# Gate and up weights of an expert in one 8 MB transfer, and the output in five stores

### Which function is being tuned?

```python
def hierarchical_moe(h, w_grp, b_grp, w_exp, b_exp, w_gate_up, w_down):
    ...
    y = jnp.zeros((N, D), jnp.float32)
    for g in range(N_GROUPS):
        sl = slice(g * EXPERTS_PER_GROUP, (g + 1) * EXPERTS_PER_GROUP)
        gu = jnp.einsum('nd,edf->nef', xt, w_gate_up[sl])     # 2048 x 1024 per expert: 8 MB
        gate, up = jnp.split(gu, 2, axis=-1)
        act = jax.nn.silu(gate) * up * combine[:, sl, None].astype(gu.dtype)
        y = y + jnp.einsum('nef,efd->nd', act, w_down[sl])    # 512 x 2048 per expert: 4 MB
    return y.reshape(B, T, D).astype(h.dtype)

    # in reference(), for the layer
    h = rmsnorm(x, norm_ffn[l])
    x = x + hierarchical_moe(h, w_grp[l], b_grp[l], w_exp[l], b_exp[l], w_gate_up[l], w_down[l])
```

### What was edited?

The four gate/up slots of an expert become one request of 8 MB, with 64 KB runs per partition, which waits until slot 3 has been read. A partition now holds 16 consecutive rows of the gate/up weights in place of two times 8, and the copies that order the rows of x and the gain follow that order. The last expert's gate/up come as one transfer of 4 MB and two of 2 MB. The output is stored in five pieces, three from SyncE's queue and two from ScalarE's, and two of the eight sums change places.

```diff
-    sums = [[(1, 0, px[1][:]), (0, 1, pj[1][:, 512:1024]), (0, 2, px[2][:]), (0, 3, px[3][:])],
-            [(0, 0, pj[1][:, 0:512]), (1, 1, pj[0][:, 0:512]), (1, 2, pj[0][:, 512:1024]), (1, 3, px[0][:])]]
+    sums = [[(0, 0, px[1][:]), (0, 1, pj[1][:, 512:1024]), (0, 2, px[2][:]), (0, 3, px[3][:])],
+            [(1, 0, pj[1][:, 0:512]), (1, 1, pj[0][:, 0:512]), (1, 2, pj[0][:, 512:1024]), (1, 3, px[0][:])]]
+    ov = out[0].rearrange("(a p) d -> p a d", p=P)
+
+    def store(e, nov, tt, c, n):
+
+        e.wait_ge(S("summed"), (nov + NE) * 8 + 4 * tt + c + n)
+        e.dma_start(ov[:, tt, c * 512:(c + n) * 512], x_sb[:, tt, c * 512:(c + n) * 512]).then_inc(S("out_done"), 16)
...
         def weight_runs(e, pair):
 
             if pair < 2:
-                return gexp_w[bass.ds(e, 1), pair * 1024:(pair + 1) * 1024, :].rearrange("e (p k) c -> p (e k c)", k=8)
+                return gexp_w[bass.ds(e, 1), :, :].rearrange("e (p k) c -> p (e k c)", k=16)[:, pair * 8192:(pair + 1) * 8192]
             return down_w[bass.ds(e, 1), :, :].rearrange("e (p k) c -> p (e k c)", k=4)
...
-        def expert(e, n, pairs=range(3)):
-
-            for pair in pairs:
-                if pair == 0:
-                    sp.wait_ge(S("used1"), n - 1)
-                elif pair == 1:
-                    sp.wait_ge(S("used3"), n)
-                else:
-                    sp.wait_ge(S("down_done"), n)
-                expert_pair(e, pair)
+        def gate_up(e, n):
+
+            sp.wait_ge(S("used3"), n)
+            sp.dma_start(RING[:, 0:4, :].rearrange("p s c -> p (s c)"),
+                         gexp_w[bass.ds(e, 1), :, :].rearrange("e (p k) c -> p (e k c)", k=16)).then_inc(S("pair0"), 16)
+
+        def down(e, n):
+
+            sp.wait_ge(S("down_done"), n)
+            expert_pair(e, 2)
         for s_ in range(2):
             sp.wait_ge(S(f"used{s_}"), 1)
             expert_slot(2, s_)
         sp.wait_ge(S("used3"), 1)
         expert_slot(1, 3)
-        expert(1, 1, (2,))
-        expert(2, 2, (1, 2))
+        down(1, 1)
+        sp.wait_ge(S("used3"), 2)
+        sp.dma_start(RING[:, 2:4, :].rearrange("p s c -> p (s c)"), weight_runs(2, 1)).then_inc(S("pair0"), 16)
+        down(2, 2)
         with sp.Fori(3, NE - 1) as e:
-            expert(e, e)
-        expert(NE - 1, NE - 1, (0,))
+            gate_up(e, e)
+            down(e, e)
         sp.wait_ge(S("used3"), NE - 1)
-        expert_slot(NE - 1, 2)
+        sp.dma_start(RING[:, 0:2, :].rearrange("p s c -> p (s c)"), weight_runs(NE - 1, 0)).then_inc(S("pair0"), 16)
+        expert_slot(NE - 1, 2, None, "last_first")
         expert_slot(NE - 1, 3, None, "last_second")
...
-        sp.wait_ge(S("summed"), (nov + NE) * 8 + 5)
-        sp.dma_start(ov[:, 0, :], x_sb[:, 0, :]).then_inc(S("out_done"), 16)
-        for c in range(2):
-            sp.wait_ge(S("summed"), (nov + NE) * 8 + (6 + 2 * c))
-            sp.dma_start(ov[:, 1, c * 1024:(c + 1) * 1024], x_sb[:, 1, c * 1024:(c + 1) * 1024]).then_inc(S("out_done"), 16)
-        sp.wait_ge(S("out_done"), 48)
+        store(sp, nov, 0, 0, 2)
+        store(sp, nov, 1, 0, 2)
+        store(sp, nov, 1, 3, 1)
+        sp.wait_ge(S("out_done"), 80)
...
-        item_loop(act, item_act)
+        nov = item_loop(act, item_act)
+        store(act, nov, 0, 2, 2)
+        store(act, nov, 1, 2, 1)
...
                 elif s_ == 0:
-                    pe.wait_ge(S("pair0"), n * 16)
-                elif s_ == (3 if peeled == 1 else 2):
+                    pe.wait_ge(S("pair0"), (n + 1) * 16)
+                elif peeled is not None and s_ == (3 if peeled == 1 else 2):
                     pe.wait_ge(S("pair1"), (n + 2) * 16)
+                elif s_ == 2 and peeled is None:
+                    pe.wait_ge(S("last_first"), ((n + 1) >> 5) * 16 + 1)
                 elif s_ == 3 and peeled is None:
                     pe.wait_ge(S("last_second"), ((n + 1) >> 5) * 16 + 1)
```

More of the change, by code:

```diff
@@ L1505, in router_loads @@
             sp.dma_start(wro[:, :, NG:NROUTE], i_["w_exp"][0].rearrange("(k p) c -> p k c", p=P)).then_inc(S("router_in"), 16)
-            sp.dma_start(gfp[:].rearrange("p (q j) -> p q j", q=2), i_["norm_ffn"][0].rearrange("(q p j) -> p q j", q=2, j=8)).then_inc(S("router_in"), 16)
+            sp.dma_start(gfp[:], i_["norm_ffn"][0].rearrange("(p j) -> p j", j=16)).then_inc(S("router_in"), 16)
             sp.dma_start(brt[:, 0:NG], i_["b_grp"].broadcast_to([P, NG])).then_inc(S("router_in"), 16)
@@ L1611, in _ @@
                 eo = sp.value_load(NOV[0:1, bass.ds(n + 1, 1)], min_val=0, max_val=NE - 1)
-                expert(eo, n + NE)
-        ov = out[0].rearrange("(a p) d -> p a d", p=P)
-        sp.wait_ge(S("summed"), (nov + NE) * 8 + 5)
-        sp.dma_start(ov[:, 0, :], x_sb[:, 0, :]).then_inc(S("out_done"), 16)
-        for c in range(2):
-            sp.wait_ge(S("summed"), (nov + NE) * 8 + (6 + 2 * c))
-            sp.dma_start(ov[:, 1, c * 1024:(c + 1) * 1024], x_sb[:, 1, c * 1024:(c + 1) * 1024]).then_inc(S("out_done"), 16)
-        sp.wait_ge(S("out_done"), 48)
+                gate_up(eo, n + NE)
+                down(eo, n + NE)
+        store(sp, nov, 0, 0, 2)
+        store(sp, nov, 1, 0, 2)
+        store(sp, nov, 1, 3, 1)
+        sp.wait_ge(S("out_done"), 80)
         sp.wait_ge(S("gates_out0"), 16 * 6)
@@ L1652, in keep_rows @@
         def keep_rows(tt):
-            act.activation(h2[:, tt, :].rearrange("p (c j q) -> p c j q", c=2, j=8), x_sb[:, tt, :].rearrange("p (c q j) -> p c j q", c=2, j=8),
+            act.activation(h2[:, tt, :].rearrange("p (j q) -> p j q", j=16), x_sb[:, tt, :].rearrange("p (q j) -> p j q", j=16),
                            ACT.Copy, scale=stat[:, 8 + tt:9 + tt]).then_inc(S("n2_x"), 1)
@@ L1737, in choose_first_rows @@
                     mm = pe.matmul(pj[1][c * 32:(c + 1) * 32, 0:512], oh[:, tt, :],
-                                   x_sb[:, tt, c // 2 * 1024:(c // 2 + 1) * 1024].rearrange("p (q j) -> p q j", j=8)[:, :, c % 2 * 4:c % 2 * 4 + 4],
+                                   x_sb[:, tt, :].rearrange("p (q j) -> p q j", j=16)[:, :, c * 4:(c + 1) * 4],
                                    start=tt == 0, stop=tt == TT - 1)
@@ L1847, in turned_rows @@
                               gfp[:].rearrange("p (q j) -> p j q", q=4).unsqueeze(3).to_broadcast([P, 4, 4, 32]), ALU.mult).then_inc(S("xt_ready"), 1)
+        dve.memset(zr[:, 4:5], 0.0).then_inc(S("last_first"), 1)
         dve.memset(zr[:, 5:6], 0.0).then_inc(S("last_second"), 1)
```

### What does the profiler show before the change?

The page is one execution under the profiler, slowest core; times in us unless marked ns, Lnnn a source line. Parts: engine busy times, 40 slices in busy tenths (PEclk is TensorE's granted clock), DMA queues, the critical chain, the costliest instruction groups (busy, mean ns, idle before and its releaser), DMA issues.

```text
span 1678.0 us, 26211 instructions
## 1 busy us (share of the span) xinstructions
PE 1364.9 (81%) x10769; PEld 874.6 (52%) x10769; DVE 591.8 (35%) x1026; ACT 466.8 (28%) x800; POOL 606.8 (36%) x466
## 2 busy tenths in 40 slices
PE   8999999999999999998776776667576676667575
PEld 8998877788887788874322222222222222222222
DVE  1451345457647534115323232322323231322323
ACT  5443544543463466433100010101001010101000
POOL 6776987787897898850000000000000000000000
PEclk9999999999999999999889887989989887989988
DMA  9944554544455498949999999999999999999996
GB/s 319 241 155 148 200 176 164 176 163 151 151 188 188 131 317 312 350 183 406 422 435 430 432 434 430 434 429 434 429 434 430 433 432 431 435 428 435 429 434 286
DMA packets 98421, 546.81 MB, mean 326 GB/s; under 512 B 20100, under 2 KB 22712, under 8 KB 84408
## 3 DMA queue, kind: packets, MB, share of 16 engines
q1 hardware_dynamic: 98104, 545.93, 81.4%
q10 hardware_dynamic: 256, 0.03, 0.0%
HBM read 537.53 MB, written 8.39 MB: 325 GB/s over the span
## 4 chain that ended last, share of the span: by engine, by line
DMA 44%; PE 9%; DVE 1%; issue 1%; SPq 0%; DVEq 0%; ACT 0%
DMA ring<-in_w_down 44%; PE pj L1800 7%; PE px L1746 1%; DVE x_sb L1965 0%; PE pj L1728 0%; SPq L1523 0%; PE px L1753 0%; DVE h2t L685 0%; DVEq L1968 0%; DVE above L1896 0%; DVE tile__142 L1898 0%; DVE xt L1846 0%; DVE ohw L1949 0%; DVE pick L1920 0%; DVE sel L1921 0%
## 5 line engine op out<-in xcount | busy, mean ns | idle before, releaser
L457 POOL TENSOR_TENSOR wr<-ring,wr 128x512 fp32r<-128x512 f32 (+1 forms) x458 | 604.7, 1349 | 135.3 <-ACT wr L452 131.0
L1777 PE MATMUL px<-ring,xt 128*32 128x256 f32 x4000 | 318.1, 483 | 216.3 <-DMA ring<-in_w_gate_up 214.5
L493 PE MATMUL pj<-wr,hr 128*128 128x512 f32 x1920 | 452.7, 393 | 1.1 <-issue 0.8
L493 PEld LDWEIGHTS pj<-wr,hr 128*128 128x128 f32 x1920 | 355.9, 188 | 82.7 <-issue 7.8
L1777 PEld LDWEIGHTS px<-ring,xt 128*32 128x32 f32 x4000 | 149.7, 134 | 393.5 <-DMA ring<-in_w_gate_up 254.2
L452 ACT ACTIVATE wr<-ring 128x512 fp32r<-128x512 f32 (+1 forms) x464 | 276.6, 621 | 234.5 <-PE pj L493 167.7
L1670 ACT ACTIVATE sgm<-px 128x128 f32<-128x128 f32 x32 | 8.9, 277 | 593.5 <-PE px L1789 593.5
L1800 PE MATMUL pj<-ring,act_t 128*32 128x512 f32 x1024 | 125.3, 606 | 40.0 <-DMA ring<-in_w_down 40.0
L1951 DVE COPY gu<-px 128x256 f32<-128x256 f32 x32 | 13.6, 424 | 381.0 <-PE px L1777 381.0
L501 PE MATMUL pj<-hr,wr 128*128 128x256 f32 x1104 | 137.4, 284 | 3.6 <-ACT wr L452 2.0
L501 PEld LDWEIGHTS pj<-hr,wr 128*128 128x128 f32 x1104 | 133.4, 188 | 5.5 <-issue 2.4
(11 more groups left out here) (346 smaller groups left out, 925.5 us busy)
## 6 DMA issues: line engine op xcount, KB each, us to landing
ring<-in_w_gate_up SPq DMA_DIRECT2D x58, 4096.0 KB, 23.5
ring<-in_w_down SPq DMA_DIRECT2D x30, 4096.0 KB, 24.4
ring<-in_w_in SPq DMA_DIRECT2D x41, 2048.0 KB, 8.1
ring<-in_w_gate_up SPq DMA_DIRECT2D x9, 2048.0 KB, 11.7
ring<-in_w_out SPq DMA_DIRECT2D x8, 2048.0 KB, 10.3
ring<-in_w_branch SPq DMA_DIRECT2D x8, 1024.0 KB, 7.2
gsb<-gates_d SPq DMA_DIRECT2D x12, 512.0 KB, 6.6
ring<-in_w_down SPq DMA_DIRECT2D x3, 2048.0 KB, 15.2
```

The source lines that it names most:

```text
L457: e.tensor_tensor(half(lo), src, half(hi).bitcast(F32), ALU.subtract).then_inc(S(done), 1)
L493: mm = pe.matmul(bank[:, tt * 512:(tt + 1) * 512], a_(ah, tt), wu[wh], start=first and n == 0, stop=last and n == 2)
L1777: mm = pe.matmul(px[1][c * 32:(c + 1) * 32, 0:256], xt[:, j, s_ * 32:(s_ + 1) * 32], cols[:, :, c % 2 * 2:c % 2 * 2 + 2], start=s_ == 0 an ...
```

### What were the times without the change?

| | before |
|---|---|
| median of three runs | 1678.47 us |
| profiled execution, its own time | 1679.82 us |
| its span | 1678.0 us |
| PE busy | 1364.9 us (81%) |
| PEld busy | 874.6 us (52%) |
| DVE busy | 591.8 us (35%) |
| ACT busy | 466.8 us (28%) |
| POOL busy | 606.8 us (36%) |
| HBM read over the span | 537.53 MB |
| chain that ended last: DMA of the down weights | 44% of the span |
| DMA share in the last 20 of 40 slices | 9 tenths or more in nearly all |

### What did the forecast say?

Weight transfers were taken to pace the expert loop; 8.95 + 1.75 - 9.7 us up to 2.45 us, likely 1.5 us, in about 28 experts adds 42 us, less perhaps 2 us returned: 1718 us, range 1692 to 1745 us.

### Did it help?

| | before | after |
|---|---|---|
| median | 1678.12 us (4 runs) | 1742.55 us (1741.59 to 1745.82, 4 runs) |
| profiled execution, its own time | 1679.82 us | 1741.75 us |
| its span | 1678.0 us | 1739.8 us |
| PE busy | 1364.9 us (81%) | 1326.1 us (76%) |
| PEld busy | 874.6 us (52%) | 869.9 us (50%) |

A forecast was written before the change was run, and what follows sets the result against it.

The forecast's parts named there:

- the queue would run dry once per expert: Expert loop: the DMA queue is empty 1.0 to 2.45 us, likely 1.5 us, in each of about 28 experts; 42 us more.
- The matmuls: Gate/up matmuls after the full landing: 7.70 us at full clock plus 1.25 to 2.7 us after idleness, 8.95 to 10.4 us.
- the latency of the new request: Expert loop, from issuing the next gate/up request until it reaches data: estimated 1.75 us, from a 64 KB load's 1.9 us.
- The other way that was allowed for: Expert loop: TensorE holds full clock, 7.7 + 1.75 us fit within 9.7 us, queue never empties, 1674 us; chance of faster 0.13.
- The return of 2 us from stores and longer runs: Split output stores and longer weight-transfer runs: perhaps 2 us returned, since the queue was already full.

### Why was the prediction right in its direction and short in its sum?

The main cause: after the change, the request for the next 8 MB is issued only when the gate/up matmuls are done, and these now start only when all 8 MB have landed. By then the 4 MB of down weights, the only other work in the queue, are through: in one expert they landed at 1190.9 us and the request was issued at 1190.96 us, and over the loop the two lay within 0.9 us of each other. The new bytes landed 21.95 us after it, where 8 MB in a full queue take 19.4 us. The period of an expert rose from 29.14 to 31.37 us, and 28 experts times 2.23 us are 62 of the 64 us. Two runs show that it is the lateness and not the transfer. With three quarters of the gate/up matmuls left out, the same 8 MB request came 5.8 us before the down weights landed, and the kernel took 1673.7 us, 5.8 us less than before the change. With gate and up as two requests of 4 MB at the same late moment, it took 1732.6 us.

- That the queue would run dry once per expert, and the kernel become slower for it, held: between the two transfers there was on average 1.1 us without any packet under way. 1742.55 us lies in the stated range of 1692 to 1745 us, but near its top and 25 us above the stated likeliest time of 1718 us. That it lies inside owes something to luck: the upper end allowed for matmuls of 10.4 us, longer than they were on average, and that made up for a latency taken too short.
- The matmuls were put at 8.95 to 10.4 us, from 7.70 us at the full clock plus what a lower clock had cost pairs that followed a wait. Measured: 8.7 to 10.3 us, on average 9.25 us, with a granted clock of 0.73 to 0.84, that is, partly at 1.2 and partly at 2.4 GHz. The size was right. Keeping TensorE busy with 104 transposes while it waited held the clock at 1.00 and the matmuls at 7.5 us, and the kernel took 1697.0 us: without the lower clock 17 us of loss are left in place of 64 us. The Trainium skill's page "TensorE: Matmul & The Clock Gate" says in Part 1 that a gate sets the clock by how busy the engine has been, half rate when idle. These two runs agree: 9.43 us of matmuls after 12.44 us of idleness against 7.51 us after 0.80 us.
- The term that was mis-sized is the latency of the new request. It was taken as 1.75 us from a 64 KB load into an idle queue that took 1.9 us. Measured, a request into the empty queue landed 21.95 us later, 2.5 us more than the 19.4 us of streaming 8 MB. Of these 2.5 us, about 1.2 us passed on average before an engine began its first new packet, and 0.67 us is that these first packets took 3.09 us in place of 2.42 us; the remaining 0.6 us or so are not split further. A second, small term was left out, the 0.2 us from the last matmul to the request. With 9.25 + 2.5 + 0.2 us, less 9.7 us, the loss is 2.25 us in each expert in place of the 1.5 us that was stated, and 28 x 2.25 = 63 us in place of 42 us. The Trainium skill's page "DMA: Bandwidth & Descriptors" gives, in "Anatomy of one DMA — SWDGE (gpsimd) path", a fit of about 2.0 us plus the bytes over 436 GB/s for GpSimd's path; an estimate from it for 8 MB is 21.2 us, and SyncE's queue here took 0.7 us more.
- The other way that was allowed for was that at the full clock 7.7 + 1.75 us fit within 9.7 us, the queue never empties, and the time is 1674 us. The run with 104 transposes and the clock at 1.00 refutes it: 7.5 us of matmuls, a landing about 22 us after each request, a period of about 29.6 us and 1697 us, 17 us slower than before. With 2.5 + 0.2 us in place of 1.75 us the sum is 10.2 us and no longer fits.
- The return of 2 us from stores and longer runs was about right for the stores alone. The span now ends 5.15 us after the last sum, not 7.09 us: 1.9 us. The longer runs, where the queue stayed full, gave 0.07 us per expert (29.07 against 29.14 us); after the change the queue did not stay full.

What fell with the experiments is the simple rule that a request ahead of the landing by its latency costs nothing. Changing only the request of the old kernel to the late moment, with matmuls that still began at half the data, cost 22 us (1701.2 us). Keeping the early first request but starting the matmuls only at the full landing cost 23 us (1702.3 us). Leaving out half of the gate/up matmuls left 24 us of loss (1703.0 us). In these three the request came on average 3.5 to 3.7 us before the last of the 16 engines finished the down weights, but only 1.3 to 1.6 us before the first did, so that engines stood without a packet for 0.3 to 0.5 us per expert each, and the packets with which they began again took longer. With 104 transposes the request was 1.9 us ahead of the last engine and 1.3 us ahead of the first; engines were empty for 0.13 us, and it lost less (17 us). With three quarters of the matmuls left out it was 3.8 us ahead of the first, and no engine was ever empty. Two things stay open: why packets take longer after a gap, and why with half of the matmuls the sixteenth new packet began only 3.6 us after the request, when with 104 transposes it took 1.8 us.

### What carries over to other kernels?

Before two transfers are merged, count from the landing: the work that must end before the buffer is free again, plus the time until a new request brings data, has to be clearly less than what is still queued. Take the lead to the first engine that runs out, not to the landing. Here a request 5.8 us ahead of the landing lost nothing, 3.5 to 3.7 us ahead on average lost about 0.8 us per expert, and one at the landing lost 2.2 us. A merged transfer also moves the start of the work to the last byte, lengthens the wait ahead of it, and with that can lower TensorE's clock just where the work has become critical: here the matmuls took 9.25 us after 12.4 us of waiting and 7.5 us where TensorE was kept busy.

### What did the runs show that was not expected?

- A DMA share near 1 is no proof that nothing is lost. With the request alone made late, with the matmuls alone made late, and with half of the matmuls left out, the share was 0.99 and the rate 417 to 419 GB/s; with 104 transposes they were 1.00 and 424 GB/s, against 432 GB/s at 1.00 before the change. The share counts the time that packets take, and behind a gap they took longer: 2.9 to 3.1 us for 64 KB in place of 2.42 us.
- Runs of 64 KB in place of 32 KB per partition gave almost nothing in a full queue: 433 GB/s, with three quarters of the gate/up matmuls left out, against 432 GB/s before the change.
- Fifty transposes ahead of the gate/up matmuls that left 6.6 us of idleness changed little (matmuls 8.7 to 10.3 us, 1739.2 us), while 104 that left 0.80 us held a granted clock of 1.00 over the loop and brought the kernel to 1697.0 us.
